# The dense filling of each inverse level moved behind the level's second products

## The chip, the cores and the metric

The kernel runs on one core of a Trainium2 chip. The metric is the device time of one execution in microseconds (us). The time before is 1564.81 us, the median of three runs from 1564.51 to 1565.23 us.

Five engines work beside each other and meet only at semaphores: TensorE (PE in the profile, its weight loads PEld), VectorE (DVE), ScalarE (ACT), GpSimd (POOL) and SyncE (SP), which issues the DMAs. Each engine takes its own instructions in the order in which the kernel writes them.

## The reference

The model is a trunk of two layers over 512 tokens of width 1024. The first layer mixes tokens with a gated DeltaNet of 8 heads of width 128, the second with sliding-window attention; each is followed by an MLP and a per-layer gate. The change lies in the DeltaNet alone. Cut to what matters, one head computes:

```python
proj = h @ w_in                                   # q, k, v and z of all heads: the dense products
qkv  = silu(causal_depthwise_conv(proj[..., :3*1024], conv_w))
q, k = l2norm(q) * 128**-0.5, l2norm(k)           # per head
g    = cumsum(-exp(a_log) * softplus(a_logit + dt_bias))     # per chunk of 64 tokens
decay = exp(where(tri, g[:, None] - g[None, :], -inf))
lower = where(strict, (k * beta) @ k.T * decay, 0)           # 64 x 64 per chunk
a_mat = lower + eye(64)
u, w  = triangular_solve(a_mat, [v * beta, k * beta * exp(g)])   # needs the inverse of a_mat
for n in chunks:                                  # serial over the chunks
    v_new = u_n - w_n @ state
    o     = (q_n * exp(g)) @ state + (q_n @ k_n.T * decay) @ v_new
    state = state * exp(g_last) + (k_n * exp(g_last - g)).T @ v_new
o = rmsnorm(o, norm_w) * silu(z);  out = o @ w_out
```

## The kernel before

**A step and its three heads.** The DeltaNet is a pipeline over heads. The function `dn_step_pe` (PE) with its twins `dn_step_act`, `dn_step_dve` and `dn_step_pool` works on three heads at once: head `b` is in the serial recurrence over its four 128-token tiles (`walk`, `solve`, `update`), head `a = b+1` has the inverse of its triangular matrix computed, and head `p = a+1` has its dense projections computed. There are eight inverses: the first step has no `b`, six steps in a loop have all three (called the inner heads below), and the step of the last head has no `p`, so that its filling consists of output products instead.

**The inverse.** It is grown by doubling block sizes in six levels (`NL = 6`). Level `i` does, for four tiles of 128 x 128 each time:

- `lower(i)` (L815): the first products `lowT * inv` into bank BY. It waits until DVE has written `inv` in the level before (`x_ok`).
- `inv_tr(i-1)` (L831): PE transposes `inv` into bank BZ; ACT's `inverse(i)` (L923) copies it to `invT` (`xtr_ok`).
- DVE's `masked(i)` (L1028) masks the first products out of BY into `tMask` (`t_ok`).
- `corner(i)` (L824): the second products `invT * tMask` into bank BX. It waits for `t_ok` and `xtr_ok`.
- DVE's `grown(i)` (L1032) subtracts them from `inv` (`x_ok`), which releases the next `lower`.

Level 0 stands among the steps of the recurrence; the loop over levels 1 to 5 is the one that the change touches. An FP32 product shows as two records each in the profile, so `lower` and `corner` are rows of x8, the transposes rows of x4.

**The filling.** `fill(n)` puts the next `n` units of dense work of head `p` into PE's queue at that place. A unit is one k-step of one 128 x 512 output: three matmuls of 128 x 512 columns (`product`, L147, L148, L149: high times high, low times high, high times low). A head has 32 units in four outputs of eight, 16 before the level loop, 15 in it and one behind it; the last head's filling has 48 units in eight outputs of six, of which this step takes 32. The first unit of an output waits for its weight panel (`panel_lo`, counted by DVE's L139) or for the bank to have been read.

**What else stands in the level loop.** In level 2 PE also transposes the values (`values_tr`, L835), in level 4 the output of head `b` (`out_tr`, L841). ACT's queue holds, between the copies `inverse(i)`: the square and the tanh (L687) of head `p` in level 1, the four convolution taps of its second output (`taps_act`, L670) behind them, a weight cast (L131) in level 2, another tanh in level 4, four more taps behind level 5. DVE's queue holds between `masked` and `grown`: `silu_dve` (L697) in levels 1 and 4, and behind `grown` row sums, scaling and the two halves of a weight split (L139). The order on each engine is written out by hand as it stands; there is no planner.

Of the kernel before, what the change touches and what calls it, by code (L numbers as in the profile page):

```python
# [39 lines left out]
def hybrid_trunk(nc, x, p, positions, norm_mix, norm_mlp, norm_ple, norm_final,  # L40
# [4 lines left out]
    with ctx:  # L45
# [575 lines left out]
        def project_pe(pe, h, u0, u1, first=False):  # L621

            for u in range(u0, u1):
                b, k = u // KT, u % KT
                if u % (2 * KT) == 0:
                    pe.wait_ge(panel_lo, 2 * h + b // 2 + 1)
                if k == 0 and (b >= 2 or not first):
                    if b == 1:
                        pe.wait_ge(feat_ok, 4 * h - 1)
                    else:  # L630
                        pe.wait_ge(taps_ok, 3 * h + (0, 0, 1, 2)[b])
                c = (b % 2) * D + k * P
                last = product(bank[b % 2], wH[:, b // 2, c:c + P], wL[:, b // 2, c:c + P],
                               aH[:, k, :], aL[:, k, :], k == 0, k == KT - 1)
                if k == KT - 1:
                    last.then_inc(tile_done, 1)

        def out_early_pe(pe, u0, u1):

            for u in range(u0, u1):  # L640
                m, k = u // EARLY, u % EARLY
                n = N_DNOUT + m // 2
                if k == 0:
                    if m % 2 == 0:
                        pe.wait_ge(panel_lo, n + 1)
                    if m == 0:
                        pe.wait_ge(taps_ok, 3 * HEADS_A)
                    elif m == 1:
                        pe.wait_ge(feat_ok, 4 * HEADS_A - 1)
                    else:  # L650
                        pe.wait_ge(part_ok, m - 1)
                if m == 0:
                    pe.wait_ge(yl_ok, k + 1)
                c = slice(k * 256 + (m % 2) * P, k * 256 + (m % 2) * P + P)
                last = product(bank[m % 2], wH[:, n % 2, c], wL[:, n % 2, c], bH[:, k, :], bL[:, k, :], k == 0, k == EARLY - 1)
                if k == EARLY - 1:
                    last.then_inc(tile_done, 1)
# [72 lines left out]
        def dn_step_pe(pe, b, a, p, s, out0=None):  # L730
# [3 lines left out]
            def fill(n):  # L734
                if p is not None:
                    n = min(n, UNITS - done[0])
                    project_pe(pe, p, done[0], done[0] + n)
                elif out0 is not None:
                    n = min(n, OUT_UNITS - done[0])
                    out_early_pe(pe, done[0], done[0] + n)  # L740
                done[0] += n
# [67 lines left out]
            def lower(i):  # L809
                if i == 0:  # L810
                    pe.wait_ge(xtr_ok, (NL + 1) * a + 1)
                    pe.wait_ge(kd_ok, a + 1)
                else:
                    pe.wait_ge(x_ok, NL * a + i)
                per_tile(lambda t: nc.tensor.matmul(bank[BY][:, rng(t)], lowT[:, t, :], inv[:, t, :],  # L815
                                                    start=True, stop=True)).then_inc(t_done, 1)

            def corner(i):
                pe.wait_ge(t_ok, NL * a + i + 1)
                if i:  # L820
                    pe.wait_ge(xtr_ok, (NL + 1) * a + i + 1)
                else:
                    pe.wait_ge(att_ok, a + 1)
                per_tile(lambda t: nc.tensor.matmul(bank[BX][:, rng(t)], invT[:, t, :], tMask[:, t, :],  # L824
                                                    start=True, stop=True)).then_inc(p_done, 1)

            def inv_tr(i):
                pe.wait_ge(x_ok, NL * a + i + 1)
                if i == VTR:
                    pe.wait_ge(vs_tok, a + 1)  # L830
                per_tile(lambda t: nc.tensor.transpose(bank[BZ][:, rng(t)], inv[:, t, :], ident[:])).then_inc(xtr_done, 1)  # L831

            def values_tr():
                pe.wait_ge(feat_ok, 4 * a + 4)
                per_tile(lambda t: nc.tensor.transpose(bank[BZ][:, rng(t)], vF[:, rng(t)], ident[:])).then_inc(vtr_done, 1)  # L835

            def out_tr():
                if b is None:
                    return
                pe.wait_ge(on_ok, b + 1)  # L840
                per_tile(lambda t: nc.tensor.transpose(bank[BS][:, rng(t)], oTok[:, t, :], ident[:])).then_inc(otr_done, 1)  # L841
# [42 lines left out]
            for i in range(1, NL):  # L884
                lower(i)
                inv_tr(i - 1)
                fill(1)
                corner(i)
                if i == VTR:
                    values_tr()  # L890
                fill(2)
                if i == NL - 2:
                    out_tr()
            inv_tr(NL - 1)
# [253 lines left out]
        def dn_pe(pe):  # L1148
            project_pe(pe, 0, 0, 4, first=True)
            gates_pe2(pe)  # L1150
            project_pe(pe, 0, 4, 24, first=True)
            gates_pe3(pe)
            project_pe(pe, 0, 24, UNITS, first=True)
            dn_step_pe(pe, None, 0, 1, 1)
            with pe.Fori(0, PAIRS) as i:
                dn_step_pe(pe, 2 * i, 2 * i + 1, 2 * i + 2, 0)
                dn_step_pe(pe, 2 * i + 1, 2 * i + 2, 2 * i + 3, 1)
            done = dn_step_pe(pe, HEADS_A - 2, HEADS_A - 1, None, 0, 0)
            dn_step_pe(pe, HEADS_A - 1, None, None, 1, done)
# [909 lines left out]
```

## Time and profile before

| | |
|---|---|
| median of three runs | 1564.81 us |
| profiled execution | 1569.98 us |
| its span, first to last instruction | 1567.9 us |
| mean granted TensorE clock | 0.964 of full speed |
| DeltaNet steps with an inverse | about 88 to 454 us of the span |
| PE busy in the span | 1487.9 us |
| DVE, ACT, POOL busy | 815.0, 583.0, 264.8 us |

The profile is one execution recorded by the hardware profiler. A timeline row gives the start of an instruction or of a run of equal ones, how long until the last of them ends, engine, line, operation, what it writes and reads, and the count; square brackets at its end give the engine's idle time just before and who ended it. PE's matmuls are pipelined: a row lasts until its last result has landed, and the next row can start earlier, so durations overlap and the cost of a block is read from start to start.

### The profile page before, as it was taken

How to read it: one execution, taken by the hardware profiler on the slowest of the kernel's cores; microseconds unless marked ns; L12 is line 12 of the kernel's file. 1: busy time of each engine (PE TensorE's matmuls, PEld its weight loads, DVE VectorE, ACT ScalarE, POOL GpSimd, SP SyncE). 2: the span in 40 equal slices, each digit the busy share in tenths (PEclk: the TensorE clock that was granted, in tenths of full speed). 3: DMA queues.
4: the chain of work that ended last, by engine and by line, in shares of the span. 5: the costliest groups of instructions: out<-in, count | busy, mean ns of one | idle time of the engine just before them, and what ended most of it. 6: DMA issues, size and time to landing. Idle time of an engine off the chain costs nothing.

```text
span 1567.9 us, 19496 instructions
## 1 busy us (share of the span) xinstructions
PE 1487.9 (95%) x7294; PEld 1218.6 (78%) x7294; DVE 815.0 (52%) x1137; ACT 583.0 (37%) x954; POOL 264.8 (17%) x266
## 2 busy tenths in 40 slices
PE   6799999999988999999998989698999999999997
PEld 4688888888877888888887867555888888888776
DVE  4446666566647434343455567486443443435733
ACT  5333434434215323132333432386332322323344
POOL 3534434445203100000002120000201000000212
PEclk9899999999999999999999989679999999999998
DMA  5221121210112223323232316410322323222211
GB/s 142 54 54 29 53 54 27 54 47 20 41 54 94 95 94 107 102 85 107 81 107 82 81 39 155 103 28 15 107 98 91 101 88 107 91 97 94 95 54 54
DMA packets 145059, 120.74 MB, mean 77 GB/s; under 512 B 23617, under 2 KB 140642, under 8 KB 144994
## 3 DMA queue, kind: packets, MB, share of 16 engines
q1 hardware_dynamic: 144466, 119.34, 25.4%
q8 instruction: 42, 0.69, 0.2%
q10 hardware_dynamic: 528, 0.52, 0.1%
q14 instruction: 23, 0.19, 0.0%
HBM read 112.50 MB, written 2.10 MB: 73 GB/s over the span
## 4 chain that ended last, share of the span: by engine, by line
PE 78%; DVE 8%; ACT 4%; issue 3%; SPq 3%; DVEq 2%; POOL 1%; DMA 0%; ACTq 0%; POOLq 0%
PE psum L147 21%; PE psum L149 21%; PE psum L148 21%; PE psum L824 3%; PE psum L815 2%; SPq L1682 2%; DVE wL L139 2%; ACT wH L131 1%; PE psum L831 1%; ACT taps L670 1%; PE psum L1764 1%; DVE hT L1449 1%; DVE aL L1265 1%; PE psum L1763 1%; DVE acc L1908 1%
## 5 line engine op out<-in xcount | busy, mean ns | idle before, releaser
L147 PE MATMUL psum<-aH,wH 128*128 128x512 f32 x896 | 363.8, 406 | 7.6 <-DVE wL L139 4.3
L149 PE MATMUL psum<-aL,wH 128*128 128x512 f32 x896 | 351.3, 392 | 0.0
L148 PE MATMUL psum<-aH,wL 128*128 128x512 f32 x896 | 350.4, 391 | 0.0
L139 DVE TENSOR_TENSOR wL<-wRaw,wH 128x2048 fp32r<-128x2048 f32 (+2 forms) x126 | 251.3, 1998 | 138.8 <-ACT wH L131 133.2
L147 PE MATMUL psum<-bH,wH 128*128 128x512 f32 x720 | 288.6, 401 | 7.7 <-DVE pleT L1854 3.4
L148 PE MATMUL psum<-bH,wL 128*128 128x512 f32 x720 | 283.7, 394 | 0.0
L149 PE MATMUL psum<-bL,wH 128*128 128x512 f32 x720 | 283.3, 394 | 0.0
L131 ACT CAST wH<-wRaw 128x2048 fp32r<-128x2048 f32 (+2 forms) x110 | 199.0, 1814 | 193.7 <-PE psum L149 191.8
L147 PEld LDWEIGHTS psum<-aH,wH 128*128 128x128 f32 x896 | 169.5, 189 | 41.3 <-DVE wL L139 4.8
L149 PEld LDWEIGHTS psum<-aL,wH 128*128 128x128 f32 x896 | 168.7, 188 | 36.4
L148 PEld LDWEIGHTS psum<-aH,wL 128*128 128x128 f32 x896 | 169.6, 189 | 30.8 <-issue 0.5
L147 PEld LDWEIGHTS psum<-bH,wH 128*128 128x128 f32 x720 | 137.3, 191 | 38.9 <-DVE wL L139 4.5
L149 PEld LDWEIGHTS psum<-bL,wH 128*128 128x128 f32 x720 | 137.1, 190 | 29.2
L148 PEld LDWEIGHTS psum<-bH,wL 128*128 128x128 f32 x720 | 137.4, 191 | 27.4 <-issue 0.5
L1275 POOL COPY sqSum<-sqT 128x512 f32<-128x512 f32 x6 | 3.7, 623 | 745.7 <-ACT sqT L1258 745.7
L1434 DVE TENSOR_TENSOR hid<-hid 128x512 f32<-128x512 f32 x64 | 44.3, 692 | 151.5 <-ACT hid L1417 151.5
L1417 ACT ACTIVATE hid<-psum 128x512 f32<-128x512 f32 x64 | 38.3, 598 | 211.0 <-PE psum L149 211.0
L1444 DVE TENSOR_TENSOR acc<-psum,acc 128x512 f32<-128x512 f32 x64 | 44.1, 690 | 137.3 <-PE psum L149 137.3
L923 ACT COPY xScaled<-psum 128x512 f32<-128x512 f32 x56 | 33.0, 588 | 157.9 <-PE psum L831 128.0
L1278 POOL TENSOR_TENSOR sqSum<-sqSum,sqT 128x512 f32<-128x512 f32 x42 | 58.4, 1390 | 145.3 <-ACT sqT L1258 144.3
L670 ACT ACTIVATE taps<-psum,colsB 128x512 f32<-128x512 f32 (+1 forms) x96 | 58.0, 690 | 17.0 <-DVE work L697 12.5
L824 PEld LDWEIGHTS psum<-xScaled 128*128 128x128 f32 x384 | 46.9, 192 | 21.0 <-ACT xScaled L923 13.9
(271 smaller groups left out, 1808.8 us busy)
## 6 DMA issues: line engine op xcount, KB each, us to landing
wRaw<-in_mlp_w_up SPq DMA_DIRECT2D x64, 512.0 KB
wRaw<-in_mlp_w_down SPq DMA_DIRECT2D x64, 512.0 KB
wRaw<-in_dn_w_in SPq DMA_DIRECT2D x32, 512.0 KB
wRaw<-in_ple_w_gate SPq DMA_DIRECT2D x16, 512.0 KB
wRaw<-in_sw_w_in SPq DMA_DIRECT2D x16, 256.0 KB
wRaw<-in_sw_w_out SPq DMA_DIRECT2D x16, 256.0 KB
wRaw<-in_dn_w_out SPq DMA_DIRECT2D x8, 384.0 KB
work<-in_x SPq DMA_DIRECT2D x4, 512.0 KB, 5.0
```

Source lines behind the costliest of these rows:

```text
L131: last = [nc.scalar.copy(o, r) for o, r in zip(panel_parts(wH, slot, n, True), panel_parts(wRaw, slot, n, False))][-1]
L139: last = [nc.vector.tensor_tensor(o, r, h_.bitcast(F32), ALU.subtract) for o, r, h_ in zip(*([v if half is None else v[:, half * v.shape[1 ...
L147: nc.tensor.matmul(o, wh, xh, start=first, stop=False)
L148: nc.tensor.matmul(o, wl, xh, start=False, stop=False)
L149: return nc.tensor.matmul(o, wh, xl, start=False, stop=last)
L670: last = nc.scalar.activation(taps[:, c, c:S], bank[b % 2][:, 0:S - c], ACT.Copy, scale=convW[:, CONV - 1 - c, bass.ds(b * HEADS_A + h, 1)])
L824: per_tile(lambda t: nc.tensor.matmul(bank[BX][:, rng(t)], invT[:, t, :], tMask[:, t, :], start=True, stop=True)).then_inc(p_done, 1)
L923: c_.copy(dst, t4(bank[BZ])).then_inc(xtr_ok, 1)
L1278: nc.gpsimd.tensor_tensor(sqSum[:], sqSum[:], sqT[:, m % 2, :], ALU.add).then_inc(sq_used, 1)
L1417: nc.scalar.activation(hid[:, m % 2, :], bank[m % 2], ACT.Relu).then_inc(hid_f, 1)
L1434: nc.vector.tensor_tensor(hid2[:, m % 2, :], hid[:, m % 2, :], hid[:, m % 2, :], ALU.mult)
L1444: nc.vector.tensor_tensor(acc[:, m, :], bank[4 + m % 2], acc[:, m, :], ALU.add).then_inc(down_read, 1)
```

## The change

In levels 1 to 5 the single unit between the transposes and `corner` goes behind `corner`, where two units stood already. The number of units, their order and every other instruction stay as they are.

```diff
             for i in range(1, NL):
                 lower(i)
                 inv_tr(i - 1)
-                fill(1)
                 corner(i)
                 if i == VTR:
                     values_tr()
-                fill(2)
+                fill(3)
                 if i == NL - 2:
                     out_tr()
             inv_tr(NL - 1)
```

## Rows read from the trace of the kernel before

**Rows 1.** The page, busy time: engine, busy us, share of the span, instructions.
```profile
PE 1487.9 (95%) x7294; PEld 1218.6 (78%) x7294; DVE 815.0 (52%) x1137; ACT 583.0 (37%) x954; POOL 264.8 (17%) x266
```

**Rows 2.** Busy time by stretch, an inner step: stretch, length, engines, PEclk, DMA share, GB/s.
```profile
165.00:213.00 48.00, 47.70 (x310) 40.80 (x309) 30.25 (x55) 19.42 (x31) 21.88 (x18) 1.00 0.17 45
```

**Rows 3.** Timeline of PE, levels 1 to 3 of an inner head.
```profile
186.88 1.16 PE L815 MATMUL psum<-xScaled,work 128*128 128x128 f32 x8
187.87 0.60 PE L831 MATMUL psum<-ident,xScaled 128*128 128x128 f32 x4
188.23 0.48 PE L147 MATMUL psum<-aH,wH 128*128 128x512 f32 x1
...
189.15 1.16 PE L824 MATMUL psum<-xScaled 128*128 128x128 f32 x8
190.06 0.48 PE L147 MATMUL psum<-aH,wH 128*128 128x512 f32 x1
...
191.63 1.16 PE L815 MATMUL psum<-xScaled,work 128*128 128x128 f32 x8
...
194.11 1.16 PE L824 MATMUL psum<-xScaled 128*128 128x128 f32 x8 [0.20 <-ACT xScaled L923]
...
196.92 1.05 PE L815 MATMUL psum<-xScaled,work 128*128 128x128 f32 x8
...
199.09 1.16 PE L824 MATMUL psum<-xScaled 128*128 128x128 f32 x8
200.00 0.48 PE L147 MATMUL psum<-aH,wH 128*128 128x512 f32 x1
...
200.79 0.39 PE L147 MATMUL psum<-aH,wH 128*128 128x512 f32 x1
...
201.48 1.05 PE L815 MATMUL psum<-xScaled,work 128*128 128x128 f32 x8
```

**Rows 4.** Timeline of ACT, levels 1 and 2 of the same head.
```profile
188.51 0.59 ACT L923 COPY xScaled<-psum 128x512 f32<-128x512 f32 x1 [3.25 <-PE psum L831]
...
191.16 2.42 ACT L670 ACTIVATE taps<-psum,colsB 128x512 f32<-128x512 f32 x4 [1.02 <-DVE sqT L697]
193.45 0.60 ACT L923 COPY xScaled<-psum 128x512 f32<-128x512 f32 x1
```

**Rows 5.** All copies of the inverse: duration ns min/median/max, first and last start.
```profile
L923 ACT COPY xScaled<-psum x55: 585/587/604, 93.5 to 454.4; 128x512 f32<-128x512 f32 x55
```

**Rows 6.** Timeline of DVE, level 1 of the same head.
```profile
190.28 0.69 DVE L697 SCALAR_TENSOR_TENSOR sqT<-work,taps 128x512 f32<-128x512 f32 x1 [1.51 <-ACT work L687]
190.89 0.68 DVE L1032 TENSOR_TENSOR xScaled<-xScaled,psum 128x512 f32<-128x512 f32 x1
```

**Rows 7.** Timeline of PE, the first head, level 1 to level 2.
```profile
94.25 1.13 PE L824 MATMUL psum<-xScaled 128*128 128x128 f32 x8
...
96.60 1.05 PE L815 MATMUL psum<-xScaled,work 128*128 128x128 f32 x8
```

**Rows 8.** Timeline of PE, the last head, levels 3 and 4.
```profile
442.04 0.49 PE L147 MATMUL psum<-bH,wH 128*128 128x512 f32 x1 [1.79 <-DVE wL L139]
...
442.84 1.41 PE L815 MATMUL psum<-xScaled,work 128*128 128x128 f32 x8
...
447.28 0.48 PE L147 MATMUL psum<-bH,wH 128*128 128x512 f32 x1
```

**Rows 9.** Busy time by stretch, last head and attention (columns as in rows 2).
```profile
444.00:446.00 2.00, 2.00 (x9) 1.72 (x8) 1.29 (x2) 0.59 (x1) 0.00 (x0) 0.50 1.02 416
...
1021.00:1023.00 2.00, 0.82 (x8) 0.62 (x6) 1.76 (x5) 1.94 (x10) 0.00 (x0) 1.00 0.01 4
1023.00:1025.00 2.00, 2.00 (x6) 0.59 (x6) 1.81 (x6) 1.93 (x8) 0.00 (x0) 0.66 0.00 0
...
1061.00:1063.00 2.00, 1.52 (x12) 1.11 (x11) 1.90 (x3) 1.94 (x9) 0.00 (x0) 1.00 0.00 0
...
1089.00:1091.00 2.00, 0.51 (x3) 0.32 (x3) 0.69 (x1) 1.78 (x2) 0.00 (x0) 1.00 0.00 0
```

## The prediction

> **What bounds the kernel now.** I read the busy times first: PE works 95% of the span and no other engine more than 52% [rows 1], so a stretch in which PE stands still is paid in full unless something later gives it back. Next come the stretches: in an inner step of the DeltaNet, 48 us long, PE is busy 47.70 us at full clock, DVE 30.25, ACT 19.42, and the DMA engines work at a share of 0.17 [rows 2]. The reader is to see that PE is the bound there too, with nearly no idle time left, and that no transfer presses. Then the timelines of PE, ACT and DVE side by side through the levels of one inner head [rows 3, 4, 6], because the busy share cannot tell whether PE's order has room: the question is what `corner` waits for once nothing stands in front of it.
>
> **What covers the wait now.** In level 1 the transposes start at 187.87, the one filling unit at 188.23, `corner` at 189.15 [rows 3]. ACT's copy of the transposes runs from 188.51 for 0.59, to 189.10 [rows 4]; `corner` starts 0.05 behind that. So `corner` is released by the copy, not by the unit: the unit stands inside a gap of 189.15 - 188.23 = 0.92 us that is there anyway. The same releaser is named where the gap shows, in level 2, with 0.20 us of idle time [rows 3]. The copy is the same everywhere, 585 to 604 ns in all 55 of them [rows 5], and nothing in the change makes it start earlier: it waits for the transposes, and these keep their place behind `lower`.
>
> **The change part by part.** *Unit taken out of the gap:* saves nothing. `corner` stays 1.28 us behind the start of the transposes (189.15 - 187.87), and PE idles from the end of the transposes, 188.47, to 189.15, 0.68 us in each level. Queued behind the waiting `corner` are all filling units, the other transposes and the next `lower`; PE takes them in order, so none slides into the gap. Who waits for those: ACT's taps and DVE's `grown`, all later in the same level or behind it.
>
> *Unit added behind `corner`:* the second unit of a block costs 201.48 - 200.79 = 0.69 us, the first 0.79 (200.79 - 200.00) [rows 3]. Two units behind `corner` already cover `grown`: in level 3 `lower` follows 201.48 - 200.00 = 1.48 us behind the block's start, just the sum of both units, so `lower` did not wait. A third unit is then 0.69 us of pure length.
>
> *What is given back, inner heads.* Level 1: from the block to `lower` it takes 191.63 - 190.06 = 1.57, that is 0.09 over the 1.48, a wait for `grown`, which ends at 190.89 + 0.68 = 191.57 because `silu_dve` at 190.28 stands before it [rows 6]. The third unit covers that: minus 0.09. Level 2: from `lower` to `corner` 194.11 - 191.63 = 2.48, against 199.09 - 196.92 = 2.17 in level 3, because the copy starts only at 193.45, behind four taps that run from 191.16 for 2.42 [rows 4]. These taps hang on the `silu` of level 1 and do not move, while `lower` of level 2 comes 0.60 later (0.69 - 0.09); then the taps are done by the time the transposes are, and `lower` to `corner` is 2.17: minus 0.31. Levels 3 to 5 give back nothing that I can see. An inner head: 5 x 0.69 - 0.09 - 0.31 = 3.05 us; six of them 18.3 us.
>
> *First head.* It has no recurrence and no wait at `lower` (96.60 - 94.25 = 2.35 [rows 7], against 2.39 from 199.09 to 201.48): 5 x 0.69 = 3.45 us.
>
> *Last head.* In level 3 the last of the units opens an output and waits 1.79 us for its weights [rows 8]. DVE writes them behind `grown` of this level, so relative to `corner` they stay where they are; one more unit in front fits into the 1.79: cost 0. In level 4 PE runs at half clock behind that idle time (0.50 in the first of these rows [rows 9]), and the unit before `corner` is then longer than the gap; by doing without it `corner` comes earlier, so this level costs between 0 and 0.69; I take the middle, 0.35. Levels 1, 2 and 5 cost 0.69 each. Together 2.4 us.
>
> *The new wait itself* is not in the trace of before at this length. Below, `corner` could start right at the copy's end: 0.05 less per level, 40 x 0.05 = 2 us less. Above, the lower row to corner distance could stay at the 2.48 of level 2 in all inner heads: 6 x 0.31 = 1.9 us more. The nearest row, level 2 with an idle PE of 0.20, starts 0.06 behind its copy's end (193.45 + 0.60 = 194.05 [rows 3, 4]), as level 1 does; so I take no correction and keep both ends.
>
> *Steps beyond the loop.* At the end of a step the last transposes, their copy, and DVE's last product of head `b` all follow `corner` of level 5 and move together, so the start of the next step has the same waits. Weight panels are released by the same counts, some 3 us later per step of 48; at a DMA share of 0.17 [rows 2] nothing there becomes late. The later stages shift as a whole.
>
> **The sum.** 18.3 + 3.45 + 2.4 = 24.1 us. It is made against the profiled execution, 1569.98 us with a span of 1567.9; the median of the runs is 1564.81, 0.3% less, which is nothing on a difference of 24. Forecast: 1564.8 + 24.1 = 1589 us. The mechanism's own range is 22 to 26 by the two ends above; with the last head anywhere from 1 to 4 and the bubbles that I cannot read, 17 to 30, that is 1582 to 1595.
>
> **Rivals.** *The clock falls in the new gaps.* In the last head an idle time of 1.79 us was followed by half clock, 1.2 GHz [rows 8, 9]; in attention an idle time of 1.18 us out of two (2.00 - 0.82) was followed by a clock of 0.66, while 0.48 us idle left it at 1.00, and in one place even 1.49 (2.00 - 0.51) did [rows 9]. The new gap is 0.68, on the safe side of these rows but repeated every 5.3 us. Price of one fall: from `lower` of level 4 in the last head to the block behind its `corner` 447.28 - 442.84 = 4.44, against 200.00 - 196.92 = 3.08 at full clock: 1.36 us. One fall per head makes 8 x 1.36 = 11 us on top, 1600 us; a fall in every level 40 x 1.36 = 54, 1643 us. For it: four transposes and the gap are 1.28 us without a dense matmul, where 0.36 stood. Against it: none of these rows has a fall behind an idle time under 1.18. The Trainium skill speaks for this rival ("TensorE: Matmul & The Clock Gate", Part 4, PE-mode transpose): a transpose does not count as busy time for the clock gate as other matmuls do. By that rule the stretch that counts as idle is 1.28 rather than 0.68 us in each level; no row of this trace has transposes followed by a gap in the levels, so it neither agrees nor disagrees.
>
> *The chain sets the level, not PE's order.* If from `lower` over copy, `corner` and `grown` to the next `lower` were as long as PE's own work, the third unit would be hidden. Without the `silu` it is 2.27 (186.88 to 189.15) + 1.16 (`corner` to its end) + 0.69 + 0.1 for two hand-overs = 4.2 us, against 201.48 - 196.92 = 4.56 from `lower` to `lower`. The chain would have to be 0.3 to 0.7 longer in most levels; then the time stays within 3 us of before, 1565 to 1568.
>
> *Fewer block starts, faster.* A block's first unit costs 0.10 more than the next (0.79 against 0.69). One block less in each of 40 levels would save 40 x 0.10 = 4 us, 1561 us, if `corner` could start right behind the transposes. It decides only if the copy is done by 188.23, where the unit began; the copy begins at 188.51, so this needs the copy not to be the releaser after all.
>
> **How the numbers follow.** Forecast 84%, with 1582 to 1595. Clock 9%, most of it one fall per head or fewer, so the upper end goes to 1600. Chain 4%, fewer starts 3%. The range 1582 to 1600 leaves out the last two cases, the heavy end of the clock and some of the forecast's tails. A change below 0.2%, 3 us, cannot be told from none here: slower by more than that are the forecast and the clock, 0.93; within it the chain, 0.04; faster 0.03.
>
> **What would show it.** Right: `corner` 1.28 us behind its transposes in every level, ACT's copy ending just before; PE's waits for that copy in some 40 places, about 0.68 us each; `lower` of level 4 about 5.25 us behind that of level 3 instead of 4.56; the six inner steps about 3 us longer with PE's busy time unchanged; level 3 of the last head not longer; clock 1.00 in the inner steps. Wrong: `corner` starting less than 1 us behind its transposes, a clock below 1.00 in the levels, or level periods that stay at 4.6 to 4.7.

## The result and the profile after

The changed kernel takes 1589.22 us, the median of four runs from 1584.75 to 1591.18; beside it the kernel before took 1565.02 (1564.51 to 1570.11). The ratio is 1.0143 with a 95% interval from 1.0113 to 1.0173: slower by 24 us, where 24.1 were forecast. The profiled execution took 1589.42 us with a span of 1587.4.

First the busy line of the page, which answers to [rows 1], and the stretch of one inner step, which answers to [rows 2] (stretch, length, busy us of PE, PEld, DVE, ACT, POOL, then PEclk, DMA share, GB/s).

```profile
PE 1479.8 (93%) x7294; PEld 1218.4 (77%) x7294; DVE 812.7 (51%) x1137; ACT 583.9 (37%) x954; POOL 267.2 (17%) x266
```

```profile
171.00:222.00 51.00, 47.63 (x311) 41.58 (x310) 30.11 (x55) 19.86 (x32) 22.44 (x18) 1.00 0.16 42
```

The instructions are the same in number, and PE is as busy in the step as before, 47.63 us against 47.70; the step has become 50.7 us long instead of 47.8 (304.24 / 6 and 286.94 / 6 in the table below). What was added is idle time. The page's sum for PE, 1479.8 us, is 8 us less than in [rows 1], but a second profile of the kernel before (below) has 1479.8 as well, so that is not the change's. PE's list of waits, from 88 to 478 us of the span (engine, line, what it waited for; us in total, times, longest), names it:

```profile
PE psum L824 <- ACT xScaled L922: 27.9, 40, 0.8
PE psum L147 <- DVE wL L139: 1.1, 1, 1.1
PE psum L778 <- DVE vNew L979: 0.2, 1, 0.2
```

Forty waits, one for each of five levels in eight heads, each ended by ScalarE's copy of the transposes (L922 here, L923 before the one line fell away), 27.9 / 40 = 0.70 us each on average: 0.67 to 0.68 in the six inner heads, 0.77 in the first and the last. The same place in PE's timeline, levels 1 to 4 of an inner head, answers to [rows 3]:

```profile
192.09 1.16 PE L815 MATMUL psum<-xScaled,work 128*128 128x128 f32 x8
193.09 0.60 PE L831 MATMUL psum<-ident,xScaled 128*128 128x128 f32 x4
194.36 1.16 PE L824 MATMUL psum<-xScaled 128*128 128x128 f32 x8 [0.67 <-ACT xScaled L922]
195.28 0.48 PE L147 MATMUL psum<-aH,wH 128*128 128x512 f32 x1
...
197.44 1.05 PE L815 MATMUL psum<-xScaled,work 128*128 128x128 f32 x8
198.33 0.60 PE L831 MATMUL psum<-ident,xScaled 128*128 128x128 f32 x4
199.61 1.16 PE L824 MATMUL psum<-xScaled 128*128 128x128 f32 x8 [0.67 <-ACT xScaled L922]
...
203.12 1.05 PE L815 MATMUL psum<-xScaled,work 128*128 128x128 f32 x8
204.01 0.60 PE L831 MATMUL psum<-ident,xScaled 128*128 128x128 f32 x4
205.29 1.16 PE L824 MATMUL psum<-xScaled 128*128 128x128 f32 x8 [0.67 <-ACT xScaled L922]
206.20 0.48 PE L147 MATMUL psum<-aH,wH 128*128 128x512 f32 x1
...
208.36 1.05 PE L815 MATMUL psum<-xScaled,work 128*128 128x128 f32 x8
```

And ScalarE in levels 1 and 2, which answers to [rows 4]:

```profile
193.72 0.59 ACT L922 COPY xScaled<-psum 128x512 f32<-128x512 f32 x1 [3.25 <-PE psum L831]
...
196.38 2.42 ACT L670 ACTIVATE taps<-psum,colsB 128x512 f32<-128x512 f32 x4 [1.02 <-DVE sqT L697]
198.97 0.59 ACT L922 COPY xScaled<-psum 128x512 f32<-128x512 f32 x1 [0.17 <-PE psum L831]
```

The second products start 1.27 to 1.28 us behind the transposes, with the unit in front gone as with the unit there [rows 3]. In the first and the last head it is 1.37 us, again both with the unit and without it: the prediction's 1.28 for every level was 0.09 short there. (Level 4 of the last head is set aside, which ran at half clock in the first profile of the kernel before.) From first products to first products it takes 5.35 us in level 1 (197.44 - 192.09), 5.68 in level 2 and 5.24 in level 3, against 4.75, 5.29 and 4.56: +0.60, +0.39, +0.68, where +0.60, +0.38 and +0.69 follow from the prediction. In level 2 the copy now waits for PE (0.17) and not for the taps any more, as foreseen. The granted clock stays at 1.00 from 88 to 478 us, the steps with an inverse.

### The profile page after: what moved, and what is told of

It is laid out like the page before. It is cut to its first block, busy times and chain, and to the rows that moved or that the text cites. A ratio compares the mean times of both kernels' runs of the same rounds, so it can differ in the third digit from the quotient of the medians.

```text
span 1587.4 us, 19496 instructions
## 1 busy us (share of the span) xinstructions
PE 1479.8 (93%) x7294; PEld 1218.4 (77%) x7294; DVE 812.7 (51%) x1137; ACT 583.9 (37%) x954; POOL 267.2 (17%) x266
## 4 chain that ended last, share of the span: by engine, by line
PE 80%; DVE 8%; ACT 4%; SPq 2%; issue 2%; DVEq 2%; DMA 1%; POOL 0%; ACTq 0%; POOLq 0%
PE psum L147 22%; PE psum L149 21%; PE psum L148 21%; PE psum L824 3%; PE psum L815 3%; SPq L1681 2%; DVE wL L139 2%; ACT xScaled L922 2%; ACT wH L131 1%; PE psum L831 1%; PE psum L784 1%; DVE hT L1448 1%; DVE aL L1264 1%; DVE acc L1907 1%; PE psum L1763 1%
## 5 line engine op out<-in xcount | busy, mean ns | idle before, releaser
L922 ACT COPY xScaled<-psum 128x512 f32<-128x512 f32 x56 | 32.8, 587 | 180.4 <-PE psum L831 150.2
L824 PE MATMUL psum<-xScaled 128*128 128x128 f32 x384 | 55.3, 287 | 28.0 <-ACT xScaled L922 27.9
```

The source lines that it names most:

```text
L922: c_.copy(dst, t4(bank[BZ])).then_inc(xtr_ok, 1)
```

## The experiments

Each kernel is the kernel before with the edit shown, unless it says otherwise; the edits are cut to the lines that matter, with the number of units written out where the kernel has it in a variable. Times are medians, with ratios to the kernel before in runs beside them.

**The changed kernel again.** No edit.

> The changed kernel again, beside the others on the same chip. Theory A: +22 to +25 us against before. The levels' own share, read from the first products of the first head's level 1 to the last transposes of the last head, was +22.0 in the two profiles; the rest of the +24 in the medians should then be found to vary from run to run outside the DeltaNet.

Measured: 1590.10 us against 1567.22, ratio 1.0148 (1.0133 to 1.0164), +22.9 us. Its levels, with those of a second profile of the kernel before (below), give the account, in us from the first products of level 1 in the first head to the last transposes of the last:

| | before | before again | after | after again |
|---|---|---|---|---|
| first head | 23.64 | 23.63 | 27.07 | 27.02 |
| next six heads, transposes to transposes | 286.94 | 286.94 | 304.24 | 304.22 |
| last head, the same | 51.35 | 50.05 | 52.61 | 52.64 |
| sum | 361.93 | 360.62 | 383.92 | 383.88 |

The levels' share repeats to 0.1 us, but for the last head of the kernel before, and is 23.3 us against its second profile, 22.0 against the first. The medians' +22.9 and +24.2 agree with that within what runs vary outside of the levels: those of the kernel before alone went from 1564.5 to 1570.1 us.

**One level alone.**

```diff
-                fill(1)
+                fill(0 if i == 3 else 1)
                 corner(i)
...
-                fill(2)
+                fill(3 if i == 3 else 2)
```

> Only level 3 has its three units behind the second products; the other levels stay as before. Theory A (the second products wait for ScalarE's copy of the transposes, 1.28 us behind the transposes' start, so the unit in front stood in a gap that is there anyway, and each moved unit is 0.69 us of new length): 0.69 us in each of seven heads and 0 in the last, where the extra unit falls into the wait for the weights: +4.8 us. Rival (the chain of copy, second products and subtraction sets a level, PE's units are hidden): 0. Rival (the clock falls in a new gap): more than +8, with a granted clock below 1.00 in the levels.

Measured: 1572.35 us against 1567.22, ratio 1.0033 (1.0022 to 1.0044): +5.1 us, as the theory of the gap (theory A) says and neither rival. Level 3 of an inner head in PE's timeline:

```profile
196.17 1.05 PE L815 MATMUL psum<-xScaled,work 128*128 128x128 f32 x8
197.06 0.60 PE L831 MATMUL psum<-ident,xScaled 128*128 128x128 f32 x4
198.33 1.16 PE L824 MATMUL psum<-xScaled 128*128 128x128 f32 x8 [0.68 <-ACT xScaled L924]
...
201.41 1.05 PE L815 MATMUL psum<-xScaled,work 128*128 128x128 f32 x8
```

It is 5.24 us long, the other levels as before; in the last head, where nothing was to be paid, it is 6.68 against 6.67. The cost is one unit's length for each level, and the changed kernel shows it in all five. The levels' share of the +5.1 is 7 x 0.67 = 4.7 us. The profile also has 1.6 us outside of the levels, at the start of the last step: there the clock fell to 1.2 GHz behind a wait of 0.38 us for `vNew`, and the row is 0.79 us long. In the kernel before it took 0.49 behind a like wait, 0.39, at full clock. Here:

```profile
410.53 0.79 PE L778 MATMUL psum<-vNew,trig 128*128 128x128 f32 x2 [0.38 <-DVE vNew L981]
```

**The copy made longer.** The order of before; the first copy goes to a buffer that nobody reads (the line that sets it up is left out here).

```diff
+                if 0 < i < NL:
+                    c_.copy(scr[:], t4(bank[BZ]))
                 c_.copy(dst, t4(bank[BZ])).then_inc(xtr_ok, 1)
```

> The order of before, with ScalarE's copy of the transposes made twice in levels 1 to 5, the first time into a buffer that nobody reads. Theory A (the copy, not the unit, releases the second products before the change too): they come 0.48 us later in every level, 40 x 0.48 = +19 us. Rival (the unit, or the product masked by VectorE, holds them as much): under half of that, since the copy would have slack to fill first.

Measured: 1591.10 us against 1567.06, ratio 1.0155 (1.0138 to 1.0172). PE and ScalarE in level 3:

```profile
203.67 0.60 PE L832 MATMUL psum<-ident,xScaled 128*128 128x128 f32 x4
205.43 1.16 PE L825 MATMUL psum<-xScaled 128*128 128x128 f32 x8 [0.46 <-ACT xScaled L926]
```

```profile
204.31 0.59 ACT L925 COPY scr<-psum 128x512 f32<-128x512 f32 x1 [2.60 <-PE psum L832]
204.79 0.59 ACT L926 COPY xScaled<-psum 128x512 f32<-128x512 f32 x1
```

The second products come 1.76 us behind the transposes instead of 1.28: the whole 0.48 of the added copy arrives, although the unit is in front of them. An inner step is 50.24 us long instead of 47.85, +2.39, as 5 x 0.48 asks for. In the first head they come 1.85 us behind instead of 1.37. So the copy, not the unit, released them before the change too, and the rival that there was slack falls. The sum over the profile's levels is +19.5 us against the first profile of the kernel before, in which the clock fell in the last head as it did here; that the timed runs show 4 us more is left open, their granted clock (0.962 to 0.967, against 0.966 to 0.969 of the kernel before) suggests falls elsewhere.

**Two units in front, one behind.**

```diff
-                fill(1)
+                fill(2)
                 corner(i)
...
-                fill(2)
+                fill(1)
```

> In levels 1 to 5 two units stand in front of the second products and one behind. Theory A: the gap in front holds 0.92 us and two units need 1.48, so the second products come 0.35 to 0.56 us later; but one unit less stands behind them, where the subtraction needs 1.94 us from the start of the second products to the next first products and two units took 2.39. Net per level +0.1 (levels 3 and 5), 0 (level 1), -0.3 (level 2, whose gap is longer), -0.2 (level 4): some -2 us in all, between -4 and +3. Rival (any unit taken from behind the second products uncovers the subtraction in full): +0.25 to +0.5 us per level, +10 to +20 us.

Measured: 1564.08 us against 1567.22, ratio 0.9979 (0.9970 to 0.9988): -3.1 us. The gap is overfilled and the subtraction under-covered, and both nearly cancel, as worked out. PE from level 1 to 2 (the first row), and in level 3:

```profile
190.66 1.16 PE L815 MATMUL psum<-xScaled,work 128*128 128x128 f32 x8 [0.18 <-DVE xScaled L1033]
...
196.40 0.60 PE L831 MATMUL psum<-ident,xScaled 128*128 128x128 f32 x4
...
198.23 1.05 PE L824 MATMUL psum<-xScaled 128*128 128x128 f32 x8
199.03 0.48 PE L147 MATMUL psum<-aH,wH 128*128 128x512 f32 x1
200.06 1.16 PE L815 MATMUL psum<-xScaled,work 128*128 128x128 f32 x8
```

In level 3 the second products come 1.83 us behind the transposes instead of 1.28, and the next first products 1.83 behind them instead of 2.39; the level keeps its length, 4.55 us against 4.56. Levels 2 and 4 win 0.46 and 0.17. One step of the profile was 1.6 us longer than its like (48.81 against 47.2), at a clock that fell at its start.

**Three in front, none behind.**

```diff
-                fill(1)
+                fill(3 if p is not None else 1)
                 corner(i)
...
-                fill(2)
+                fill(0 if p is not None else 2)
```

> The mirror of the change: in levels 1 to 5 all three units stand in front of the second products and none behind, but for the last head, which keeps the order of before. Theory A, by the same rows: the second products start 0.36 + 0.79 + 2 x 0.69 = 2.53 us behind the transposes instead of 1.28, and the next first products then wait for the subtraction, 1.94 us behind the second products instead of 2.39 to 2.83. Per head +0.8 (levels 3, 5), +0.7 (level 1), +0.2 to +0.3 (levels 2, 4): +2.8, in seven heads +20 us. Rival (only the gap between transposes and second products costs, because nothing waits behind them): 0 or a little faster, from the one block start less.

Measured: 1586.50 us against 1567.06, ratio 1.0119 (1.0102 to 1.0136): +19.4 us, the rival falls. Level 3 to 4:

```profile
203.47 0.60 PE L831 MATMUL psum<-ident,xScaled 128*128 128x128 f32 x4
...
205.98 1.05 PE L824 MATMUL psum<-xScaled 128*128 128x128 f32 x8
207.81 1.16 PE L815 MATMUL psum<-xScaled,work 128*128 128x128 f32 x8 [0.78 <-DVE xScaled L1033]
```

The mirror, made in seven of the eight heads, costs nearly what the change costs: now the wait is in front of the first products, ended by VectorE's subtraction (`grown`), 1.83 us behind the second products, and these start without one, 2.51 us behind the transposes. Each level has two gaps, one behind the transposes, one behind the second products, and three units for both.

**The long copy with two in front.** The edits of *The copy made longer* and of *Two units in front, one behind* together.

> The doubled copy with two units in front of the second products and one behind. Theory A: the gap is now 1.76 us long from the transposes' start, and the transposes with two units take 1.84, so the second unit costs next to nothing there and is saved behind: about +3 us against before, 16 less than with the doubled copy in the order of before. Rival (a unit costs the same wherever it stands, only the copy's length counts): +19, as with the order of before.

Measured: 1576.86 us against 1567.06, ratio 1.0062 (1.0043 to 1.0080): +9.8, which is 14.2 less than with one unit in front, where 16 were expected. So a longer gap does take a second unit. The time itself is 7 us over the +3 expected: new waits for VectorE have appeared, in level 1 and in level 3. PE there:

```profile
193.93 1.16 PE L816 MATMUL psum<-xScaled,work 128*128 128x128 f32 x8 [0.62 <-DVE xScaled L1036]
...
202.30 1.15 PE L825 MATMUL psum<-xScaled 128*128 128x128 f32 x8 [0.39 <-DVE xScaled L1032]
```

And VectorE in level 3:

```profile
199.30 2.27 DVE L139 TENSOR_TENSOR wL<-wRaw,wH 128x1024 fp32r<-128x1024 f32 x1
201.49 0.68 DVE L1032 TENSOR_TENSOR xScaled<-psum,maskLev 128x512 f32<-128x512 f32 x1
```

In level 3 the masked product, not the copy, ends last: it stands in VectorE's queue behind a weight split that takes 2.27 us instead of the 1.22 of level 4. The level takes 5.21 us instead of 4.56. In level 1 the subtraction stands behind `silu`, which starts 0.48 us later behind the transposes than before (2.89 instead of 2.41), since the tanh that it needs is queued behind both copies; the level takes 5.24 us instead of 4.75. Levels 2 and 4 win 0.20 and 0.13, and the start of a step loses some 0.4, where PE waits half a microsecond for VectorE's `vNew`. Six steps are 9.0 us longer by this, with 1.6 in them from one fall of the clock at the start of a step; the first and the last head add 0.3 and 0.7 (against the second profile of the kernel before): 10.0 us in all.

**Bare levels.**

```diff
-                fill(1)
+                fill(1 if p is None else 0)
                 corner(i)
...
-                fill(2)
+                fill(2 if p is None else 0)
...
+            fill(0 if p is None else 15)
             inv_tr(NL - 1)
```

> Levels 1 to 5 of the first seven heads carry no units; all 15 stand in one block between the fifth level's second products and the last transposes. The last head keeps the order of before. Theory A: the bare chain takes 4.2 to 4.7 us a level, the block 0.79 + 14 x 0.69 = 10.5, in all 31.9 us from the first products of level 1 to the last transposes instead of 24.2: +54 us at full clock. Rival (the clock gate): PE is idle for half of each level, in pieces of 0.7 to 1.9 us, the size behind which the clock fell in the last head and in attention; at 1.2 GHz each level's products take about 1.8 us longer, so +9 us more per head, +110 us in all, and a granted clock near 0.5 to 0.7 in the levels.

Measured: 1626.69 us against 1567.06, ratio 1.0377 (1.0348 to 1.0405): +60 us. Both theories have a part. Of the six steps behind the first, three were 55.2 us long and three 57.2 to 57.6. A stretch of levels from one of the longer (152 to 160) and one from a shorter (207 to 212):

```profile
152.00:156.00 4.00, 3.32 (x16) 2.92 (x16) 1.49 (x4) 3.28 (x5) 2.97 (x3) 0.50 0.00 0
156.00:160.00 4.00, 3.62 (x20) 3.05 (x19) 3.01 (x4) 0.80 (x2) 1.78 (x2) 0.68 0.00 0
...
207.00:212.00 5.00, 2.79 (x23) 2.37 (x22) 3.39 (x7) 3.98 (x7) 2.83 (x3) 1.00 0.01 3
```

The reader is to see the eighth figure, PEclk: the clock fell to 1.2 GHz in the longer steps, behind idle times of 0.68 and then 1.32 us; in the shorter ones the same idle times left it at 2.4. In the step of 57.6 us it rose again and fell a second time; PE's two rows at the falls, 2.08 us long where 1.16 is full clock:

```profile
318.97 2.08 PE L815 MATMUL psum<-xScaled,work 128*128 128x128 f32 x8 [1.32 <-DVE xScaled L1033]
...
329.25 2.08 PE L815 MATMUL psum<-xScaled,work 128*128 128x128 f32 x8 [0.78 <-DVE xScaled L1033]
```

At full clock a step is 7.35 us longer than before (55.2 - 47.85), 44 us in six; the four falls in three steps make 6.3 (2.0, 2.4 for two, 2.0), and the first head, in which the clock fell as well, took 32.8 us instead of 23.64: together 59.5 us. The theory of the gap has its +54 within a few us, and the rival was right that gaps of this size can make the clock fall, but there were five falls in four of the seven heads, not one in every level.

**Levels 2 and 4 alone with two in front.**

```diff
-                fill(1)
+                fill(2 if i in (2, 4) else 1)
                 corner(i)
...
-                fill(2)
+                fill(1 if i in (2, 4) else 2)
```

> Two units in front and one behind in levels 2 and 4 alone, the levels in which transposes of their own stand behind the second products and cover the subtraction too. Theory A: -0.33 us in level 2 (its gap is 1.13 us long behind taps on ScalarE, against a unit of 0.79) and -0.17 in level 4, in some seven heads: about -3 us against before. Rival (the gap is not what makes the second products late there): 0 or slower.

Measured: 1563.52 us against 1567.22, ratio 0.9978 (0.9969 to 0.9987): -3.7 us, faster than both kernels. Level 2 of an inner head:

```profile
189.93 1.16 PE L815 MATMUL psum<-xScaled,work 128*128 128x128 f32 x8
190.93 0.60 PE L831 MATMUL psum<-ident,xScaled 128*128 128x128 f32 x4
...
192.76 1.05 PE L824 MATMUL psum<-xScaled 128*128 128x128 f32 x8
193.65 0.60 PE L835 MATMUL psum<-ident,work 128*128 128x128 f32 x4
194.01 0.48 PE L147 MATMUL psum<-aH,wH 128*128 128x512 f32 x1
194.79 1.05 PE L815 MATMUL psum<-xScaled,work 128*128 128x128 f32 x8
```

4.86 us instead of 5.29, and no wait is left in the level: the values' transposes and one unit cover the subtraction. The steps are 47.15 us long instead of 47.85. The kernel with two in front in every level is no slower, so which of the two is the better is not settled.

**The last head.** Two profiles alone (one run each, too few to time a difference of some us), of the kernel with the change in the last head only (`0 if p is None else 1` units in front) and of the kernel before.

> Only the step of the last head, whose filling is output products, has its three units behind the second products; the other seven heads keep the order of before. Read from the profile, first products of level 1 to last transposes of the last head: the prediction's term is +2.4 us against 27.42 before; the profile of the changed kernel gave +1.42, because the idle time in front of the weights was split in two there and level 4 ran at full clock. If that split is the reason, this run shows +1.4 and a granted clock of 1.00 in the level behind the wait; if the fall is a matter of chance from run to run, it may show half clock there and about +2.4.

> The kernel before once more, for its profile. If the clock falls behind the wait for the weights in the last head's level 3 whenever that wait is in one piece, level 4 is again about 6.4 us long and at half clock for some 3 us; if it is chance, level 4 may be 5.0 us at full clock, and the changed kernel's gain there is not the change's.

In the kernel before, level 3 has the same wait of 1.79 us as in [rows 8], yet this time the clock did not fall behind it. PE's rows, and the stretch behind the wait:

```profile
440.21 0.49 PE L147 MATMUL psum<-bH,wH 128*128 128x512 f32 x1 [1.79 <-DVE wL L139]
441.00 1.05 PE L815 MATMUL psum<-xScaled,work 128*128 128x128 f32 x8
...
446.06 1.06 PE L815 MATMUL psum<-xScaled,work 128*128 128x128 f32 x8
```

```profile
441.00:443.00 2.00, 2.00 (x16) 1.71 (x14) 0.91 (x2) 0.47 (x1) 0.00 (x0) 1.00 0.93 242
```

Level 4 takes 5.06 us, against 6.36 at half clock in the first profile. With the change in the last head alone the clock stayed at 1.00 as well, level 4 took 5.73, and from the first products of level 1 to the last transposes it was 28.85 us: +2.7 against the second profile of before (26.11), +1.4 against the first (27.42). So the fall varies between executions of one kernel. The wait in one piece, 1.77 to 1.79 us, stands in the last head of six profiles of these kernels, and the clock fell behind it in two of them (the kernel before and the copy made longer). Where the change splits it, into 0.77 and 1.1 us, it fell in none of four (the changed kernel twice, level 3 alone, the last head alone). Whether the split makes a fall rarer is not shown by so few.

## Why the prediction was right

The mechanism held, and the terms came out near their sizes; that the medians' +24.2 us meets the forecast 24.1 to 0.1 is luck. By the profiles the levels cost 22.0 or 23.3 us, with the two terms below that were mis-sized, and the second comparison gave +22.9.

*The unit stood in a gap that the copy sets.* Shown: the second products keep their 1.28 us when the unit goes and come 0.48 later when the copy is longer by that. The first and the last head have 1.37 in place of 1.28, with no effect on the cost.

*A third unit behind is 0.69 us of length.* Shown by the one level alone and by the levels of the changed kernel.

*What is given back in levels 1 and 2.* Right in the profile to 0.01: an inner head's levels took 27.23 us, +3.04 against 24.19, where 3.05 was forecast. First head 3.43 for 3.45 (3.39 in the second profile).

*The start of the next step has the same waits.* This step was off by a little: six steps cost 17.3 us, not 18.3, so each gave back 0.17 between its last transposes and the next step's level 1. There VectorE's last product of head `b` took 1.10 us before and 0.69 after:

```profile
212.97 1.10 DVE L1024 TENSOR_TENSOR bL<-yF,bH 128x512 f32 x1 [2.41 <-ACT bH L917]
```

```profile
221.21 0.69 DVE L1023 TENSOR_TENSOR bL<-yF,bH 128x512 f32 x1 [3.11 <-ACT bH L916]
```

The first PE product that needs VectorE's `vNew` then comes 5.01 us behind the last transposes instead of 5.18. Before, VectorE's product started while a sum of taps was running on GpSimd (from 212.26 for 1.26 us); after, it started 0.02 us ahead of one, which then took 1.80 us. That the two hold each other up fits the rows of both, but no run took that apart.

*The last head.* Level 3 cost nothing, as forecast (6.67 us in both kernels). The term of 2.4 was made against a level 4 at half clock, for which it put 0.35; at full clock, which both profiles of the changed kernel and the second of before have, level 4 costs 0.69 (5.06 to 5.75) and the step 2.56 (50.05 to 52.61). Against the first profile level 4 gained 0.61 (6.36 to 5.75) and the step cost 1.26. So 2.4 lies between the two for a reason that the prediction did not have: whether the clock falls there in the execution at hand.

*The clock.* The rival did not happen: 1.00 in every step of both profiles. The Trainium skill ("TensorE: Matmul & The Clock Gate", Part 4, PE-mode transpose) says that a transpose does not count as PE-busy the same way. With 1.28 us in each level (1.37 in the first and last head) that held nothing but transposes and idle time the clock still stayed, so the rule decided nothing here, which does not refute it. The prediction's other reason, that no fall in its rows stands behind an idle time under 1.18 us, does not carry far: in the experiments the clock fell behind 0.38 us at another place (one level alone, above).

*The chain and the block starts.* Bare levels show the chain's length in an inner head at full clock: 4.75 us in level 1 and 4.42 to 4.59 in levels 2 to 4, where 4.2 was put together. Level 1 took 4.75 us before as well, so there the chain set the level already, as the 0.09 given back says. The chain was thus nearer to PE's order than the prediction had it (4.45 against 4.56 in level 3), but too short to hide a unit of 0.69. Fewer block starts brought nothing, since the second products could not start earlier.

## What to carry to other kernels

Where an engine works in order and two waits alternate in its queue, measure each gap from the row that opens it to the releaser's end, and give it as many filling units as fit. A unit in front of a waiting instruction is free as long as the releaser ends later; moved to a place that is already covered it costs its full length. The start-to-start distances show this; PE's busy time does not, 47.70 us a step before and 47.63 after.

## What the runs showed of the hardware

- Behind the same idle time of 1.79 us the clock fell in one execution and not in another; behind 0.68 and then 1.32 us it fell in three of six like steps of one execution. Such a fall cost 1.2 to 2.0 us in the bare levels and 1.3 in the last head (6.36 - 5.06).
- The clock also fell at the start of a step, once each in the profiles of four kernels of the experiments, behind an idle time of only 0.50 us (the long copy with two in front), 0.38 (one level alone), 0.32 (three in front) or none that the profile shows (two in front). PE had worked through sixteen products of one column each there, 1.84 us in all, shortly before. Other steps with the same work kept 1.00; a fall there cost 1.6 us (48.81 against 47.2, two in front).
- VectorE's weight split of 128 x 1024 took 1.22 us in level 4 and 2.27 in level 3 of the kernel with the long copy and two in front, where a sum of taps on GpSimd (1.26 us) ran beside it; whether that is the cause was not tried.
